# Value columns of the input projections: tokens instead of weights as the stationary side

### What does this kernel compute?

```python
u = h @ w_in_even[i]
aq, ak, av, ag, bq, bk, bv, bg = jnp.split(u, even_splits, axis=-1)
a_out = diff_attention(aq..., ak..., av..., ...)
b_out = swa_sink_attention(bq..., bk..., bv..., ...)
mixed = jnp.concatenate([a_out * jax.nn.silu(ag), b_out * jax.nn.silu(bg)], axis=-1)
...
u = h @ w_in_odd[i]
cq, ck, cv, cg = jnp.split(u, 4, axis=-1)
```

### What does the change do?

In layer 0 the blocks of `v0_a` and in layer 1 those of `v1` get the kind "rows" in place of "v". For a group of this kind every product uses 128 tokens of the operand `at` as the stationary side and 128 columns of the weights `wt` as what streams: 4 token tiles x 12 = 48 matmuls a product, each into a quarter of the bank. The blocks then come out with tokens on partitions, and ScalarE copies them from `full_out`. `v0_b`, which shares its group with keys, stays "v".

```diff
-        seconds = [sum(k != "v" for k in kinds[:n]) for n in range(4 * G + 1)]
+        seconds = [sum(k in ("qk", "gate") for k in kinds[:n]) for n in range(4 * G + 1)]
...
                 act.wait_ge(taken, taken_at(n))
+                if kind == "rows":
+                    nc.scalar.activation(hi_out[:, buf, :].bitcast(F32), full_out[:, buf, :], ACT.Copy).then_inc(act_done, 1)
+                    return
...
                 if kinds[n - 2] == "v":
                     dve.wait_ge(v_turned, v_index[n - 2] + 1)
+                elif kinds[n - 2] == "rows":
+                    dve.wait_ge(act_done, n - 1)
                 else:
                     dve.wait_ge(dve_done, seconds[n - 1])
...
-                if kind == "v":
+                if kind in ("v", "rows"):
                     return
...
                 step = 0
+                if kinds[4 * e] == "rows":
+
+                    for c in range(HK):
+                        for wt, at in ((w_hi, a_hi), (w_hi, a_lo), (w_lo, a_hi)):
+                            for t in range(TPB):
+                                last = nc.tensor.matmul(rows_of(bank)[:, t, :], at[k][:, c, t * P:(t + 1) * P], wt[:, k, c, :],
+                                                        start=starts and step == 0, stop=step == 3 * HK * TPB - 1, skip_group_check=True)
+                                step += 1
+                    last.then_inc(mm_done, 1)
+                    return
                 for c in range(HK):
...
-                + [("v", 1.0, "v0_a", c * P) for c in range(4)] + [("gate", 1.0, None, c * P) for c in range(4)]
+                + [("rows", 1.0, "v0_a", c * P) for c in range(4)] + [("gate", 1.0, None, c * P) for c in range(4)]
...
-               + [("v", 1.0, "v1", c * P) for c in range(8)] + [("gate", 1.0, None, c * P) for c in range(8)])
+               + [("rows", 1.0, "v1", c * P) for c in range(8)] + [("gate", 1.0, None, c * P) for c in range(8)])
```

### What did one profiled run look like?

The page is one execution under the profiler, slowest core; times in us unless marked ns, Lnnn a source line. Parts: engine busy times, 40 slices in busy tenths (PEclk is TensorE's granted clock), DMA queues, the critical chain, the costliest instruction groups (busy, mean ns, idle before and its releaser), DMA issues. The chain is left out here.

```text
span 2592.4 us, 46314 instructions
## 1 busy us (share of the span) xinstructions
PE 2392.8 (92%) x17816; PEld 1976.5 (76%) x17816; DVE 1521.9 (59%) x2877; ACT 1139.5 (44%) x2400; POOL 1072.5 (41%) x853
## 2 busy tenths in 40 slices
PE   5999999997999998899979999899997999998998
PEld 4787778875877876678867888788886888887887
DVE  6444664435897886755554423744223888887555
ACT  4333343334677775612133333433332666665221
POOL 6777758771000003211058877678774201000000
PEclk9999999997999999999989999999998999999999
DMA  3555434458365224556434544344433453543452
GB/s 130 178 167 171 161 119 150 148 165 182 91 143 125 55 87 135 160 206 249 157 119 155 174 111 141 114 154 159 142 98 130 155 182 132 171 145 111 156 201 82
DMA packets 220745, 376.76 MB, mean 145 GB/s; under 512 B 54980, under 2 KB 108912, under 8 KB 219504
## 3 DMA queue, kind: packets, MB, share of 16 engines
q1 hardware_dynamic: 199376, 296.21, 35.5%
q0 software_dynamic: 19792, 75.50, 9.7%
q10 hardware_dynamic: 1360, 2.10, 0.2%
HBM read 236.33 MB, written 142.90 MB: 146 GB/s over the span
## 5 line engine op out<-in xcount | busy, mean ns | idle before, releaser
L1092 PE MATMUL p_acc<-p_operands,p_w_hi 128*128 128x512 f32 x1600 | 611.7, 393 | 5.7 <-DVE p_full_out L959 5.4
L1092 PE MATMUL p_acc<-share,p_w_hi 128*128 128x512 f32 x1024 | 385.3, 397 | 12.0 <-DVE p_operands L735 5.7
L310 POOL TENSOR_TENSOR p_w_lo<-p_w_raw,p_w_hi 128x512 fp32r<-128x512 f32 x240 | 333.2, 1397 | 150.3 <-ACT p_w_hi L573 150.0
L1092 PEld LDWEIGHTS p_acc<-p_operands,p_w_hi 128*128 128x128 f32 x1600 | 302.5, 190 | 67.9 <-POOL p_w_raw L328 4.7
L1092 PE MATMUL p_acc<-share,p_w_lo 128*128 128x512 f32 x896 | 350.7, 391 | 0.0
L573 ACT ACTIVATE p_w_hi<-p_w_raw 128x512 fp32r<-128x512 f32 x252 | 156.6, 624 | 245.3 <-POOL p_w_raw L328 106.4
L1092 PE MATMUL p_acc<-share_low,p_w_hi 128*128 128x512 f32 x624 | 248.8, 399 | 11.5 <-DVE p_operands L735 6.1
L1092 PE MATMUL p_acc<-share_low,p_w_lo 128*128 128x512 f32 x624 | 245.1, 393 | 0.0
L1092 PEld LDWEIGHTS p_acc<-share,p_w_hi 128*128 128x128 f32 x1024 | 192.5, 189 | 54.0 <-DVE p_operands L735 8.5
L865 DVE SCALAR_TENSOR_TENSOR p_lo_out<-p_full_out,p_hi_out 128x512 fp32r<-128x512 f32 x116 | 122.5, 1056 | 182.5 <-ACT p_hi_out L590 182.5
L1891 DVE CUSTOM_DVE_ANT_0 c_prob<-c_logits,c_bias 128x640 f32<-128x640 f32 (+4 forms) x256 | 179.5, 738 | 70.7 <-PE c_logits L1806 53.6
(11 more groups left out here) (283 smaller groups left out, 4766.6 us busy)
## 6 DMA issues: line engine op xcount, KB each, us to landing
scr_qh<-p_hi_out SPq DMA_DIRECT2D x116, 256.0 KB, 2.5
scr_ql<-p_lo_out SPq DMA_DIRECT2D x116, 256.0 KB, 2.6
p_w_raw<-in_w_in_even POOLq DMA_DIRECT2D x26, 1024.0 KB, 7.3
scr_gt<-p_hi_out SPq DMA_DIRECT2D x128, 128.0 KB, 2.0
ready_w<-in_w_in_odd POOLq DMA_DIRECT2D x16, 1024.0 KB, 7.0
p_w_raw<-in_w_in_odd POOLq DMA_DIRECT2D x16, 1024.0 KB, 6.9
share<-scr_qh SPq DMA_DIRECT2D x28, 512.0 KB, 9.1
share<-scr_ql SPq DMA_DIRECT2D x28, 512.0 KB, 10.2
```

The source lines that it names most:

```text
L310: nc.gpsimd.tensor_tensor(w_lo[:, k, :, :], w_source(e, k), w_hi[:, k, :, :].bitcast(F32), ALU.subtract).then_inc(w_made, 1)
L1092: last = nc.tensor.matmul(bank[:, :], wt[:, k, c, :], at[k][:, c, :], start=starts and step == 0, stop=step == 3 * HK - 1, skip_group_chec ...
```

### How long did it take before?

| | before |
|---|---|
| times of three runs, us | 2592.52, 2592.29, 2589.63 |
| median, us | 2592.29 |
| span of the profiled execution, us | 2592.4 |
| TensorE busy | 2392.8 us (92%), 17816 matmuls |
| TensorE weight loads busy | 1976.5 us (76%) |
| VectorE, ScalarE, GpSimd busy | 1521.9, 1139.5, 1072.5 us (59, 44, 41%) |
| mean granted TensorE clock | 0.974 |

### Did it help?

Run time went up by 7.7%.

| | before | changed |
|---|---|---|
| median, us | 2590.96 (4 runs) | 2789.95 (4 runs, 2788.31 to 2791.47) |
| ratio | | 1.0771, 95% interval 1.0758 to 1.0783 |
| span of the profiled execution, us | 2592.4 | 2789.7 |
| matmuls | 17816 | 20648 |
| TensorE busy, us | 2392.8 | 2590.3 |

A forecast was written before the change was run, and what follows sets the result against it. TensorE was taken to bound the input projections. From 2592 us, dearer products add 220 to 248 us and saved turning takes off about 22: about 2809 us, 8 in 10 between 2782 and 2835.

The forecast's parts named there:

- That TensorE sets the pace in the projections: Second input projection: TensorE busy all of 100 us, GpSimd 84, VectorE 42, ScalarE 35, so TensorE's change reaches the end.
- The price of the products: Value groups of the projections: 84 products at 5.3 to 5.7 us instead of 2.71, adding 220 to 248 us.
- The upper bound: Spacing of 0.118 us for the new matmuls, from sixteen 128x128 attention matmuls in 2.05 us; 5.7 us a product.
- The pair of score matmuls: Logits of the differential attention: two matmuls of the new kind in 0.44 us, held not to contradict the spacing.
- The saved turning: Value blocks: 48 of 52 no longer turned, 192 transposes at 0.38 us per four plus 4.2 us waits, about 22 us.
- The strongest way to a faster kernel: Value products: loads stay hidden behind 128 columns, products keep 2.71 us, about 2570 us; chance of faster 0.03.

### Why was the prediction right, and which term was too dear?

**The main cause.** The changed kernel is 199 us slower because its 84 value products consist of 48 matmuls whose weight loads are not hidden. A product was 12 matmuls that each streamed 512 columns. Every matmul, also one that holds the same weights as the one before, brings a load of its own, and 128-column loads followed each other at best every 0.111 us. At 512 streamed columns matmuls started every 0.226 us and the load had room. At 128 they start every 0.1114 us and the weight loads are busy for 100 us of 100. A product went from 2.71 to 5.35 us, and 84 x 2.64 us is 222 us, of which the dropped turning gives back 22. When the stationary side was halved to 64 columns, with streams and count unchanged, the spacing fell to 0.060 us and the kernel took 2583.3 us.

**That TensorE sets the pace in the projections, so that its time goes straight to the end: right.** With the turning alone taken out of the kernel before, it took 2568.3 us instead of 2590.2 us, while GpSimd was as busy as before. In the changed kernel GpSimd is busy 40 us of 100 in value groups, 84 before.

**The price of the products, forecast at 220 to 248 us: the mechanism right, the size at the low end.** The forecast said that four times as many weight loads would no longer hide, and took the spacing between 0.111 us (weight loads of the first attention) and 0.118 us (matmuls of the same burst). Measured was 0.1114 us, and the products cost 2789.95 us less the 2568.3 us of the kernel without turning, 221.7 us. The upper bound is the term that was mis-sized. It came from sixteen matmuls in 2.05 us, with 0.28 us for one of them taken off and the rest divided by fifteen. In the trace of the kernel before, the first of them stands apart (TensorE's timeline with the burst's first matmul alone, then with the other fifteen):

```profile
697.64 0.38 PE L1377 MATMUL a_o<-ready_v,a_prob_t 128*128 128x128 f32 x1
697.85 1.84 PE L1377 MATMUL a_o<-ready_v,a_prob_t 128*128 128x128 f32 x15
```

The second starts 0.21 us after the first. From there fifteen take 1.84 us, and with 0.275 us for the last one that leaves 0.112 us from start to start, the same as between the loads. So 0.118 us was 0.112 us with the start of the burst spread over it. The pair of score matmuls that was held not to contradict it (0.44 us for two) shows the same: by such a reading it would give 0.16 us, and it too has a first matmul that lasts longer, 326 ns against 276. With 0.111 us alone the forecast would have been 2790 us. The 2809 us named lay even a little above the middle of what its own terms gave (2790 to 2818 us).

**The saved turning, forecast at 22 us: right.** Taking it out of the kernel before gave 22 us (14 to 23 by the interval): TensorE was busy 18 us less, which is 192 transposes at 0.38 us for each four, and the rest is waits.

**The strongest way to a faster kernel, that the loads stay hidden even behind 128 columns (2570 us): it doesn't exist here.** It would need a load every 0.056 us. With 64 streamed columns and loads still 128 columns wide the spacing stayed at 0.112 us while the clock was full, so shortening the stream doesn't bring loads closer.

**Is it the swap? No.** With the weights kept as stationary side and the turning kept, but each matmul cut into four of 128 columns, the kernel took 2808.79 us, 218.6 us more than before. The layout that the change wanted is free; the shorter streams that come with it are not. A product with tokens as stationary side can stream only 128 columns here, because a block of Strassen's scheme is 128 weight columns wide.

**What the prediction didn't ask: whether TensorE's clock would hold.** It did: the granted clock is 1.00 in the value groups. It need not have: with 64 columns streamed in place of 128 and the same loads it fell to 0.50 (from 2.4 to 1.2 GHz) and the kernel took 3193.48 us. So the forecast had some luck in this.

The Trainium skill, "TensorE: Matmul & The Clock Gate", section "LDWEIGHTS (loading the stationary operand)", gives a load the time of its columns over 1.2, whatever the number of rows. An estimate by it is 107 ns for 128 columns and 53 ns for 64. At the full clock the trace comes near the first as a spacing (0.1114 us between starts, though the record of one load lasts 0.192 us) and doesn't contradict the second (0.060 us, which streaming 128 columns may set as well). At the granted clock of 0.50 loads of 128 columns were 0.2133 us apart, and the measurement decides. The same page, section "Weight-path perf modes — Fast Weight Load (FWL) and DoubleRow", says that the quick way of loading is used for 128 weights when the type is not FP32. No run here shows another type, so whether these products in a 16-bit type would be free of this cost stays open.

### What carries over to other kernels?

Before turning matmuls round to save a transpose, count the matmuls, for each brings its load. At the full clock a 128-column load every 0.11 us was a floor in these float32r products. It set the pace with 128 columns streamed and was hidden with 256 (0.120 us a matmul) and with 512 (0.226). Here 0.38 us of transposes in each of 48 blocks was traded for 84 products at 2.64 us more. Read a matmul's price from the distance of starts in a full stretch and from the weight loads' busy share, not from its mean: 275 and 393 ns stand for 111 and 226.

### What did the runs show of the hardware that was not expected?

- A TensorE that is busy all the time can lose its clock. With 128-column loads every 0.112 us and 64 columns streamed in each matmul, the granted clock went from 1.00 to 0.50 at about 139 us, after these matmuls had begun at 133.3 us, and stayed there until a few us after the value groups ended. The same happened in each of the four stretches of value groups in this kernel. With 128 columns streamed at the same spacing it stayed at 1.00. At 0.50 the spacing of the loads is 0.2133 us, so the limit on loads goes with the array's clock. The Trainium skill, "TensorE: Matmul & The Clock Gate", section "What's actually happening", names two states, 1.2 and 2.4 GHz, and has them set by how busy the engine has been recently. The levels agree with the trace. In these rows matmuls and loads were both busy for 10 of 10 us while the clock fell (135 to 145 us).
- Four matmuls in a row with the same stationary tile made four weight loads, at the same 0.112 us as with four different ones (the kernel before with each matmul of its value products cut into four: 20840 matmuls, 20840 loads).
- At the granted clock of 0.50 (1.2 GHz) 512-column matmuls started 0.427 us apart (271.63 to 274.19 us in the kernel with 64 streamed columns), which is one column a cycle. An estimate of pure streaming at 2.4 GHz is then 0.213, 0.107 and 0.053 us for 512, 256 and 128 columns. Measured were 0.013 us more at 512 and 256 columns (0.226 and 0.120) but 0.007 us more at 128 columns with loads of 64 columns (0.060). It is no fixed price of a matmul; what it is stays open.
- The Trainium skill, same page, section "Back-to-back issue gap", gives sustained spacings of about 81 ns at 128 and 131 ns at 512 columns for pairs of load and matmul. Here they are 111 and 226 ns in float32r; the measurement decides.
